# A recurrence's masks moved behind PSUM, half of a 31-tap convolution moved to GpSimd, and the input columns reordered, in a four-mixer decoder layer on one core

## The chip, the cores and the metric

The kernel runs on one core of a Trainium2 chip. The metric is the device time in microseconds (us). The engines are TensorE (PE, with its weight loads shown as PEld), VectorE (DVE), ScalarE (ACT), GpSimd (POOL) and SyncE (SP); SP only issues transfers here. Each engine works through its own instructions in order and waits on semaphores. All data is fp32. The large products are made of three products of split operands, the small ones of the recurrence are plain fp32.

## What is computed

One layer of a hybrid decoder for 512 prompt positions and 8 streams of 4 new positions, 544 columns in all. Cut to what matters:

```python
def run_trunk(x, states, W):                      # DEPTH = 1
    x = x + 0.5 * rms(swiglu(rms(x), ffn1))
    y = token_mixing(rms(x))
    x = x + rms(y)
    x = x + 0.5 * rms(swiglu(rms(x), ffn2))

def token_mixing(h):
    pa, pb, pc, pd = split(h @ w_in)              # 1024 -> 768 + 512 + 896 + 256
    y_a = a_b * conv3(a_c * a_h)                  # A: three column pairs C, H, B
    b   = conv31(b_val * sigmoid(b_gate))         # B: depthwise, causal, width 31
    y_b = silu(layernorm(b + b_conv_b))
    y_c = rwkv7(pc)                               # C: delta-rule state, 4 heads x 64
    y_d = group_map(trailing_means(pd) - pd)      # D: windows 2, 4, 8, 16
    return concat(y_a, y_b, y_c, y_d) @ w_out
# rwkv7: S = S * w_t + (S @ -kk_t) (kk_t a_t)^T + v_t k_t^T ;  y_t = S r_t
# also returned: y and the last rows / states of every mixer (new_conv_a, new_conv_b, ...)
```

## The kernel before

Features lie on the 128 partitions, tokens on the free axis. The weights of the layer are 163 tiles of 128 output features: FFN1 88, the input projection 19, the output projection 8, and FFN2 the rest. For each tile SP loads a raw buffer (two of them, `load`, L263), ScalarE rounds it to the high part (`split_hi`, L269), VectorE takes the difference (`split_lo`, L274), and TensorE runs `product` (L290 to L292), 48 matmuls of 272 columns. A load waits until the tile two before it has been split.

**The input projection** (`mixer_pe`, `mixer_act`, `mixer_dve`) runs over m. In step m VectorE first splits tile m, then takes tile m - 2 out of PSUM (`leave`, L1459 to L1469), then does what hangs on that tile. TensorE's tile m waits for the split of tile m and for `leave` of tile m - 2. `IN_TILES` sets the order of the 19 tiles: seven of mixer C, then AC0, AC1 (C columns of A), DD0, DD1 (D), AH0, AH1, AB0, AB1 (A), BV0, BV1 (values of B), BG0, BG1 (gates of B). After BG0 and BG1 ScalarE takes a sigmoid (L1322) and VectorE multiplies it in (`glu`, L1492). AH0 and AH1 are followed by the three-tap convolution (L1504 to L1508). `pool_means` (L1434 to L1437, 16 instructions) comes at m = 16, wherever the D columns are; the running sums that it reads are made by GpSimd (L684 to L690) once DD1 is out. In steps m = 12 and 13 VectorE forms six products for mixer C (L1548 to L1553).

**SyncE's queue** (`mixer_sp`) holds the 19 input loads, then nine small stores of states: `o_shift`, four of `o_a` after a wait on `au` (both AH tiles are out), four of `o_d`; behind them the loads of the first output-projection tiles (`w_out`). In steps m = 19 and 20 VectorE splits `w_out` tiles 0 and 1 before it takes out input tiles 17 and 18, and TensorE starts the recurrence when tile 18 is out.

**The recurrence** (`wkv_pe`, `wkv_act`, `wkv_dve`) goes through four blocks t of 128 positions, two head pairs p each, in 20 numbered stages. Stages 3 to 13 invert a unit triangular matrix by levels l = 0 to 5: the part of the matrix that belongs to a level is cut out by GpSimd (`nlv`, L700, a mask constant `lev`), TensorE multiplies it by the inverse so far (L762), ScalarE copies the result (`xx`, L862), TensorE multiplies again (L770, L771), and VectorE adds it to the inverse and its transpose (`tt_`, L926). After each level VectorE calls `fill`, which does one tap, every sixth time two, of the 31-tap convolution for both halves of mixer B (`conv`, L1423, L1424), 124 instructions. `beside(t, s)` hangs other work on stage s by the table `BESIDE`: splits of finished outputs (y0 to y3) and of weights (w2, w3) in block 1, the 8 short streams (q0 to q8) in block 2, mixer B's layernorm (b_mean, b_var, b_root) and the streams' states (x0 to x3, s0, s1) in block 3.

Of the kernel before, what the change touches and what calls it, by code (L numbers as in the profile page):

```python
# [30 lines left out]
P = 128  # L31
# [19 lines left out]
LORA, K0, K1, R0, R1, V0, V1, AC0, AC1, DD0, DD1, AH0, AH1, AB0, AB1, BV0, BV1, BG0, BG1 = range(19)  # L51
IN_TILES = (16, 12, 13, 10, 11, 14, 15, 4, 5, 17, 18, 0, 1, 2, 3, 6, 7, 8, 9)
# [31 lines left out]
def constants():  # L84
# [8 lines left out]
    for n, b in enumerate(LEVELS):  # L93
        c[:, CCOL["lev"] + n * P:][:, :P] = (s // (2 * b) == t // (2 * b)) & (s // b != t // b) & (s < t)
# [9 lines left out]
    s, t = s[:32], t[:, :32]  # L104
    c[:32, CCOL["smask"]:][:, :32] = (s // NT == t // NT) & (s < t)
# [5 lines left out]
def program(nc, a, o):  # L111

    with ExitStack() as ctx:
# [540 lines left out]

        def mixer_pool(pool):
# [36 lines left out]
            for t in range(4):  # L692
                for l in range(6):
                    for p in range(2):
                        pool.wait_ge(S("r2"), 2 * t + p + 1)
                        if l >= 2:
                            wait_job(pool, t, 2 * l, p)
                        elif t:
                            wait_job(pool, t - 1, 10 + 2 * l, p)
                        pool.tensor_tensor(nlv[:, l % 2, p], nrb[:, p, :, 0],  # L700
                                           C_("lev", k=l * P).unsqueeze(1).to_broadcast([P, 2, P]), MUL
                                           ).then_inc(S("lev"), 1)
                    if (t, l) == (2, 3):
# [23 lines left out]
        def wkv_pe(pe, t, beside):  # L727
# [21 lines left out]
            for p in range(2):  # L749
                b = job(3, p)  # L750
                pe.wait_ge(S("lev"), t * 12 + p + 1)
                for h in range(2):
                    last = pe.matmul(b[:, P * h:P * h + P], nlv[:, 0, p, h], ident, start=True, stop=True)
                last.then_inc(S("job"), 1)
            beside(t, 3)
            for l in range(1, 6):
                for p in range(2):
                    b = job(2 + 2 * l, p)
                    pe.wait_ge(S("lev"), t * 12 + 2 * l + p + 1)
# [77 lines left out]
        def wkv_act(act, t, beside):  # L837
# [14 lines left out]
            for s in range(4):  # L852
                beside(t, s)
            for l in range(1, 6):
                for p in range(2):
                    s = 2 + 2 * l
                    b = done(s, p)
                    if l > 1:
                        wait_job(act, t, s - 1, p)
                    elif t:  # L860
                        wait_job(act, t - 1, 13, p)
                    act.activation(xx[:, p], b[:, 0:2 * P].rearrange("p (h c) -> p h c", h=2), ACT.Copy).then_inc(S(f"r{s}"), 1)  # L862
# [26 lines left out]
        def wkv_dve(dve, t, fill, beside):  # L889
# [8 lines left out]
            for h in range(2):  # L898
                for p in range(2):
                    b = done(1 + h, p)  # L900
                    if t:
                        wait_job(dve, t - 1, 19, p)
                        dve.wait_ge(S("lev"), (t - 1) * 12 + 10 + p + 1)
                    dve.tensor_tensor(nak[:, p, h].rearrange("p w k c -> p w (k c)"), b.rearrange("p (w c) -> p w c", w=2), mask, MUL  # L904
                                      ).then_inc(S(f"r{1 + h}"), 1)
                if h:
                    fill()
            for s in range(3):
                beside(t, s)
# [845 lines left out]
```

## Time and profile before

| | us |
|---|---|
| runs of the kernel | 1294.04, 1296.12, 1298.65; median 1296.12 |
| profiled execution, span from first to last instruction | 1293.3 |
| input projection, 445 to 579.9 | 134.9 |
| recurrence, 579.9 to 787.0 | 207.1 |
| PE busy | 1201.6 (93%) |
| DVE busy | 635.5 (49%) |
| ACT busy | 324.1 (25%) |
| POOL busy | 91.0 (7%) |

Beside its span no time of the profiled execution on its own is given; its span is 2.8 us below the median of the runs, so that differences are worked out in the span's time and laid on the median. All times of the trace count from the span's start. The share of TensorE is an average: in the input projection it is held up for single waits, in the recurrence it works in a chain with ScalarE and VectorE.

### The profile page before, as it was taken

To read this page: it belongs to the slowest core of one execution; us is meant where nothing else is said; L and a number is where in the kernel's file an instruction comes from. 1 tells how busy PE (TensorE), PEld (TensorE's weight loads), DVE (VectorE), ACT (ScalarE), POOL (GpSimd) and SP (SyncE) were. 2 spreads that over 40 slices of the span, in tenths; PEclk is the share of its full clock that TensorE was granted. 3 is DMA by queue.
4 is the path that set the end of the run, shared out by engine and by line. 5 is a ranking of instruction groups with operands and counts; after the bars stand their busy time and mean duration, and the time that the engine had idled before them with its cause. 6 is when DMAs were issued, how large, how long until landed. Compare 5 with 4: busy or idle time off the path is not lost. (4 is left out here: it accounts for less than half of the span.)

```text
span 1293.3 us, 22199 instructions
## 1 busy us (share of the span) xinstructions
PE 1201.6 (93%) x9206; PEld 1158.4 (90%) x9206; DVE 635.5 (49%) x944; ACT 324.1 (25%) x480; POOL 91.0 (7%) x94
## 2 busy tenths in 40 slices
PE   6999999999999699898789899969999999999993
PEld 6999999999998699897667768959999999999993
DVE  4443334333344858949876622465433334333445
ACT  5321121211213434122222211224121122112121
POOL 0000000000000400202311300040000000000002
PEclk9999999999999699998999867969999999999997
DMA  6322232222223022191010000303222223223211
GB/s 224 99 98 77 86 98 66 96 83 86 92 66 97 17 66 84 54 96 28 1 33 2 1 1 1 100 17 99 67 96 84 88 89 97 82 81 99 74 56 69
DMA packets 34365, 92.11 MB, mean 71 GB/s; under 512 B 10496, under 2 KB 10880, under 8 KB 34176
## 3 DMA queue, kind: packets, MB, share of 16 engines
q1 hardware_dynamic: 32576, 87.26, 23.5%
q10 hardware_dynamic: 1728, 3.99, 0.8%
q8 instruction: 44, 0.72, 0.2%
q14 instruction: 17, 0.14, 0.0%
HBM read 87.95 MB, written 3.28 MB: 71 GB/s over the span
## 5 line engine op out<-in xcount | busy, mean ns | idle before, releaser
L290 PE MATMUL ps<-xh,wh 128*128 128x272 f32 x1840 | 544.4, 296 | 37.0 <-DVE xl L382 31.1
L292 PE MATMUL ps<-xh,wl 128*128 128x272 f32 x1840 | 538.8, 293 | 0.0
L291 PE MATMUL ps<-xl,wh 128*128 128x272 f32 x1840 | 536.2, 291 | 0.0
L290 PEld LDWEIGHTS ps<-xh,wh 128*128 128x128 f32 x1840 | 352.7, 192 | 43.1 <-issue 18.3
L291 PEld LDWEIGHTS ps<-xl,wh 128*128 128x128 f32 x1840 | 353.8, 192 | 0.2
L292 PEld LDWEIGHTS ps<-xh,wl 128*128 128x128 f32 x1840 | 352.8, 192 | 0.0
L269 ACT ACTIVATE wh<-raw 128x1024 fp32r<-128x1024 f32 (+1 forms) x163 | 167.7, 1033 | 353.3 <-PE ps L292 266.5
L274 DVE TENSOR_TENSOR wl<-raw,wh 128x1024 fp32r<-128x1024 f32 (+1 forms) x163 | 190.9, 1193 | 51.8 <-ACT wh L269 51.6
L292 PE MATMUL ps<-hh,wl 128*128 128x272 f32 x704 | 202.8, 288 | 0.0
L290 PE MATMUL ps<-hh,wh 128*128 128x272 f32 x704 | 202.7, 288 | 0.0
L291 PE MATMUL ps<-hl,wh 128*128 128x272 f32 x704 | 202.1, 287 | 0.0
L497 DVE TENSOR_TENSOR h<-silu,ps 128x544 f32<-128x544 f32 x44 | 31.7, 721 | 213.7 <-PE ps L292 211.3
L291 PEld LDWEIGHTS ps<-hl,wh 128*128 128x128 f32 x704 | 132.6, 188 | 0.0
L292 PEld LDWEIGHTS ps<-hh,wl 128*128 128x128 f32 x704 | 132.3, 188 | 0.0
L290 PEld LDWEIGHTS ps<-hh,wh 128*128 128x128 f32 x704 | 132.2, 188 | 0.0
L401 POOL TENSOR_TENSOR x<-x,tb 128x544 f32<-128x544 f32 x21 | 36.9, 1766 | 957.2 <-DVE tb L421 548.0
L486 ACT ACTIVATE silu<-silu 128x544 f32<-128x544 f32 x44 | 29.0, 659 | 235.7 <-DVE silu L493 235.7
L493 DVE TENSOR_TENSOR silu<-ps,rb 128x544 f32<-128x544 f32 x44 | 31.9, 725 | 85.0 <-PE ps L292 76.2
L514 DVE TENSOR_TENSOR f<-ps,f 128x544 f32<-128x544 f32 x32 | 23.2, 725 | 89.1 <-PE ps L292 89.1
L700 POOL TENSOR_TENSOR nlv<-nak,con 128x256 f32<-128x256 f32 x48 | 40.8, 870 | 160.5 <-DVE nak L904 118.9
L1423 DVE SCALAR_TENSOR_TENSOR mixf<-zb,par,mixf 128x512 f32<-128x512 f32 x60 | 51.6, 860 | 0.0
L762 PE MATMUL ps<-tt,nlv 128*128 128x128 f32 x160 | 28.9, 325 | 15.4 <-DVE tt L926 7.5
(281 smaller groups left out, 942.3 us busy)
## 6 DMA issues: line engine op xcount, KB each, us to landing
raw<-in_w_gu SPq DMA_DIRECT2D x88, 512.0 KB, 3.7
raw<-in_w_d SPq DMA_DIRECT2D x32, 512.0 KB, 3.5
raw<-in_w_in SPq DMA_DIRECT2D x19, 512.0 KB, 3.6
raw<-in_w_d SPq DMA_DIRECT2D x16, 384.0 KB, 3.1
raw<-in_w_out SPq DMA_DIRECT2D x8, 512.0 KB, 3.7
x<-in_x ACTq DMA_DIRECT2D x8, 272.0 KB, 6.6
out_y<-x SPq DMA_DIRECT2D x8, 272.0 KB, 2.1
con<-in_con ACTq DMA_DIRECT2D x1, 1062.5 KB, 9.1
```

Source lines behind the costliest of these rows:

```text
L269: act.activation(wh[:, s % 4, 0:k, :], raw[:, s % RAW, 0:k, :], ACT.Copy).then_inc(S("w_hi"), 1 + skip)
L274: dve.tensor_tensor(wl[:, s % 4, 0:k, :], raw[:, s % RAW, 0:k, :], wh[:, s % 4, 0:k, :].bitcast(F32), SUB).then_inc(S("w_lo"), 1 + skip)
L290: pe.matmul(out[:, n], wh[:, s, j], right_h[:, j, col], start=opens and j == order[0], stop=False)
L291: pe.matmul(out[:, n], wh[:, s, j], right_l[:, j, col], start=False, stop=False)
L292: last = pe.matmul(out[:, n], wl[:, s, j], right_h[:, j, col], start=False, stop=closes and j == order[-1])
L401: pool.tensor_tensor(x[:, k], x[:, k], tb3[:, k % 3] if n == 5 else tb[:, k % 2], ADD).then_inc(S("x_ready"), 1)
L486: act.activation(silu[:, s % 2], silu[:, s % 2], ACT.Silu).then_inc(S(f"silu{q}"), 1)
L493: dve.tensor_tensor(halves(silu[:, s % 2]), pair(2 * (s % 2)), halves(rb[:]), MUL).then_inc(S(f"gate{q}"), 1)
L497: dve.tensor_tensor(halves(h32[:, s % 2]), halves(silu[:, s % 2]), pair(2 * (s % 2) + 1), MUL).then_inc(S(f"h_mul{q}"), 1)
L700: pool.tensor_tensor(nlv[:, l % 2, p], nrb[:, p, :, 0], C_("lev", k=l * P).unsqueeze(1).to_broadcast([P, 2, P]), MUL).then_inc(S("lev"), 1)
L762: last = pe.matmul(b[:, P * h:P * h + P], nlv[:, l % 2, p, h], tt_[:, p, 0, h], start=True, stop=True)
L1423: dve.scalar_tensor_tensor(y1, z1, w, y1, MUL, ADD)
```

## The change

1. `IN_TILES` puts the tiles in the order C (7), DD0, DD1, BV0, BV1, BG0, BG1, AC0, AC1, AH0, AH1, AB0, AB1. What the steps m do at fixed m (pool_means at 16, the six products at 12 and 13) stays.
2. VectorE adds the identity to the masked matrix in place (`unit`), and makes level 0 of the inverse by one mask multiplication (`tt1`). TensorE multiplies by the whole matrix in each level, and VectorE cuts out the level on the way out of PSUM (`xx`); the mask constants now hold the identity too. ScalarE then copies the new inverse whole (`tt_`). GpSimd has no part in it any more.
3. VectorE's `fill` does half 0 of the 31-tap convolution only, a tap each time and two every third time, and is called seven times in a block instead of eight. Half 1 is done by GpSimd from `glu` on: for each of 30 taps a multiplication of 512 columns, one of 32, and an addition of 544.
4. The level masks of the short streams (`q_lev`) are applied by VectorE instead of GpSimd.
5. TensorE's mean of mixer B waits for both halves (`taps0`, `taps1`).

```diff
-LORA, K0, K1, R0, R1, V0, V1, AC0, AC1, DD0, DD1, AH0, AH1, AB0, AB1, BV0, BV1, BG0, BG1 = range(19)
+LORA, K0, K1, R0, R1, V0, V1, DD0, DD1, BV0, BV1, BG0, BG1, AC0, AC1, AH0, AH1, AB0, AB1 = range(19)
...
+            pool.wait_ge(S("pool_d"), 4)
+            pool.wait_ge(S("rk"), 2)
+            pool.wait_ge(S("glu"), 2)
+            tap(pool, 0, 1).then_inc(S("taps1"), 1)
+            for k in range(1, CONVB):
+                w = par[:, PCOL["bw"] + 2 * k + 1:PCOL["bw"] + 2 * k + 2]
+                z2 = zb[:, 1, 542:].rearrange("p (b c) -> p b c", c=34)[:, :, k:k + NT]
+                if k > 2:
+                    pool.wait_ge(S("taps1"), k - 1)
+                pool.tensor_scalar(tmp2[:, k % 2, 0:NP_], zb[:, 1, k:k + NP_], w, None, MUL)
+                pool.tensor_scalar(comp(tmp2[:, k % 2, DT]), z2, w, None, MUL).then_inc(S("scaled1"), 1)
+                pool.wait_ge(S("scaled1"), k)
+                pool.wait_ge(S("taps1"), k)
+                pool.tensor_tensor(yb[:, 1], yb[:, 1], tmp2[:, k % 2], ADD).then_inc(S("taps1"), 1)
...
-                        last = pe.matmul(b[:, P * h:P * h + P], nlv[:, l % 2, p, h], tt_[:, p, 0, h], start=True, stop=True)
+                        last = pe.matmul(b[:, P * h:P * h + P], nrb[:, p, h, 0], tt_[:, p, 0, h], start=True, stop=True)
...
             for l in range(1, 6):
                 for p in range(2):
-                    s = 2 + 2 * l
+                    s = 3 + 2 * l
                     b = done(s, p)
...
-                    act.activation(xx[:, p], b[:, 0:2 * P].rearrange("p (h c) -> p h c", h=2), ACT.Copy).then_inc(S(f"r{s}"), 1)
+                    k = 0 if l < 5 else 1
+                    act.activation(tt_[:, p, k:2].rearrange("p k h c -> p (k h c)"), b[:, 256 * k:512], ACT.Copy).then_inc(S(f"r{s}"), 1)
...
             for l in range(1, 6):
                 for p in range(2):
-                    s = 3 + 2 * l
+                    s = 2 + 2 * l
                     b = done(s, p)
...
-                    dve.tensor_tensor(both, b[:, 256 * k:512], both, ADD).then_inc(S(f"r{s}"), 1)
+                    dve.tensor_tensor(xx[:, p], b[:, 0:2 * P].rearrange("p (h c) -> p h c", h=2),
+                                      C_("lev", k=l * P).unsqueeze(1).to_broadcast([P, 2, P]), MUL).then_inc(S(f"r{s}"), 1)
                 fill()
...
+                fills += 1
+                for _ in range(2 if fills % 3 == 0 else 1):
+                    if taps < CONVB:
+                        if taps == 0:
+                            dve.wait_ge(S("glu"), 1)
+                        else:
+                            dve.wait_ge(S("taps0"), taps)
+                        tap(dve, taps, 0).then_inc(S("taps0"), 1)
+                        taps += 1
```

VectorE from the split of `w_out` tile 0 to the recurrence, before (L274 splits, L1469 takes a tile out, L1492 and L1494 are `glu`, L904 is the recurrence's first mask):

```order
L274 TENSOR_TENSOR wl<-raw,wh 128x1024 [waits w_hi]
L1469 TENSOR_TENSOR mixf<-ps,rb 128x544 [waits unit_done]
L1492 TENSOR_TENSOR zb<-zb,mixf 128x512 [waits pads,b_gate]
L1494 TENSOR_TENSOR zb<-zb,mixf 128x8x4
L274 TENSOR_TENSOR wl<-raw,wh 128x1024 [waits w_hi]
L1469 TENSOR_TENSOR mixf<-ps,rb 128x544 [waits unit_done]
L1492 TENSOR_TENSOR zb<-zb,mixf 128x512 [waits pads,b_gate]
L1494 TENSOR_TENSOR zb<-zb,mixf 128x8x4
L904 TENSOR_TENSOR nak<-ps,con 128x512 [waits job,out_r]
```

The same place on VectorE after the change, from AH1 on (L277 splits, L1457 and L1467 take AH1 and, with L1462, AB0 and AB1 out, L1502 to L1506 are its three taps):

```order
L1467 TENSOR_TENSOR ub<-ub,rb 128x8x4
L1502 TENSOR_SCALAR mixf<-ub,par 128x512 [waits in_dve]
...
L1506 SCALAR_TENSOR_TENSOR mixf<-ub,par,mixf 128x32
L277 TENSOR_TENSOR wl<-raw,wh 128x1024 [waits w_hi,dve_steps]
L1462 TENSOR_TENSOR mixf<-ps,mixf 128x544 [waits unit_done]
L1467 TENSOR_TENSOR mixf<-mixf,rb 128x544 [waits dve_steps]
L277 TENSOR_TENSOR wl<-raw,wh 128x1024 [waits w_hi]
L1462 TENSOR_TENSOR mixf<-ps,mixf 128x544 [waits unit_done]
L1467 TENSOR_TENSOR mixf<-mixf,rb 128x544 [waits dve_steps]
L914 TENSOR_TENSOR nak<-ps,con 128x512 [waits job,out_r]
```

AH1 stood six tiles before the end and stands two before it now; B's `glu` is gone from the end.

SyncE's queue is the same in both kernels; after the change `au`, for which the first `o_a` waits, is signalled four tiles later:

```order
L634 DMA out_o_a<-ub 128x2 [waits au]
L635 DMA out_o_a<-ub 128x8x2
L634 DMA out_o_a<-ub 128x2
L635 DMA out_o_a<-ub 128x8x2
L639 DMA out_o_d<-db 128x15 [waits in_dve]
L640 DMA out_o_d<-db 128x8x15
L639 DMA out_o_d<-db 128x15
L640 DMA out_o_d<-db 128x8x15
L266 DMA raw<-in_w_out 128x1024 [waits w_lo] x4
```

VectorE in two levels of the inverse in block 0, before (L926 adds to the inverse, the rest is `fill`):

```order
L926 TENSOR_TENSOR tt<-ps,tt 128x512 [waits r3,job] x2
L1423 SCALAR_TENSOR_TENSOR mixf<-zb,par,mixf 128x512 [waits taps]
L1424 SCALAR_TENSOR_TENSOR mixf<-zb,par,mixf 128x32
L1423 SCALAR_TENSOR_TENSOR mixf<-zb,par,mixf 128x512 [waits taps]
L1424 SCALAR_TENSOR_TENSOR mixf<-zb,par,mixf 128x32
L926 TENSOR_TENSOR tt<-ps,tt 128x512 [waits r5,job] x2
```

and after (L933 is the mask on leaving PSUM):

```order
L933 TENSOR_TENSOR xx<-ps,con 128x256 [waits job] x2
L667 SCALAR_TENSOR_TENSOR mixf<-zb,par,mixf 128x512 [waits taps0]
L668 SCALAR_TENSOR_TENSOR mixf<-zb,par,mixf 128x32
L933 TENSOR_TENSOR xx<-ps,con 128x256 [waits job] x2
L667 SCALAR_TENSOR_TENSOR mixf<-zb,par,mixf 128x512 [waits taps0]
L668 SCALAR_TENSOR_TENSOR mixf<-zb,par,mixf 128x32
L667 SCALAR_TENSOR_TENSOR mixf<-zb,par,mixf 128x512 [waits taps0]
L668 SCALAR_TENSOR_TENSOR mixf<-zb,par,mixf 128x32
L933 TENSOR_TENSOR xx<-ps,con 128x256 [waits job] x2
```

The instruction for which the next level waits is half as wide, and one tap of one half stands between two levels instead of one tap of both.

## Rows read from the trace of the kernel before

**Rows 1.** Stages: start:end and length, busy of each engine, PEclk (granted clock), DMA share, GB/s.

```profile
544.00:580.00 36.00, 33.78 (x249) 33.25 (x250) 20.52 (x42) 8.44 (x10) 0.00 (x0) 0.95 0.96 89
580.00:618.00 38.00, 32.43 (x241) 27.85 (x242) 30.84 (x62) 9.13 (x29) 9.64 (x12) 0.91 0.20 36
753.00:787.00 34.00, 33.68 (x224) 25.77 (x224) 2.41 (x10) 5.62 (x13) 0.00 (x0) 0.50 0.00 0
```

**Rows 2.** Timeline of PE: start, duration, instruction, in brackets the idle time before it.

```profile
534.19 0.36 PE L290 MATMUL ps<-xh,wh 128*128 128x272 f32 x1 [0.97 <-DVE ub L1469]
543.86 0.36 PE L290 MATMUL ps<-xh,wh 128*128 128x272 f32 x1 [3.38 <-DVE ub L1469]
569.65 2.00 PE L1252 MATMUL ps<-mixf,dwbd 128*128 128x272 f32 x8
579.91 0.33 PE L738 MATMUL ps<-con,v 128*128 128x128 f32 x1 [2.22 <-DVE mixf L1469]
```

**Rows 3.** Timelines of SP and ACT, DMA issues and a window's DMA share.

```profile
551.07 0.43 SPq L631 DMA_DIRECT2D out_o_a<-ub  x1
559.24 20.34 SPq L263 DMA_DIRECT2D raw<-in_w_out  x4
572.17 1.06 ACT L269 ACTIVATE wh<-raw 128x1024 fp32r<-128x1024 f32 x1 [17.18 <-DMA raw<-in_w_out]
...
raw<-in_w_out SPq DMA_DIRECT2D x3, 512.0 KB, 11.4
...
554.00:563.00 9.00, 9.00 (x74) 9.00 (x73) 6.83 (x19) 0.99 (x1) 0.00 (x0) 1.00 1.90 16
```

**Rows 4.** Timelines of DVE and POOL: like instructions beside GpSimd and alone.

```profile
521.16 0.72 DVE L1544 TENSOR_TENSOR bo<-ps,v 128x544 f32<-128x544 f32 x1 [0.19 <-PE ps L1244]
523.22 2.96 DVE L1549 TENSOR_TENSOR ar<-ar,bt 128x544 f32<-128x544 f32 x1
537.41 0.72 DVE L1549 TENSOR_TENSOR ar<-ar,bt 128x544 f32<-128x544 f32 x1
...
522.79 2.80 POOL L686 TENSOR_TENSOR d<-d 128x1352 f32<-128x1352 f32 x1
```

**Rows 5.** Timeline of DVE: AH0 leaves, pool_means begins, the next split.

```profile
533.18 0.86 DVE L1469 TENSOR_TENSOR ub<-ub,rb 128x272 f32<-128x272 f32 x3
...
553.09 0.72 DVE L1434 SCALAR_TENSOR_TENSOR mixf<-d,con,db 64x496 f32<-64x496 f32 x1
...
557.98 1.23 DVE L274 TENSOR_TENSOR wl<-raw,wh 128x1024 fp32r<-128x1024 f32 x1
```

**Rows 6.** Single lines: durations in ns, min/median/max, first and last start.

```profile
L401 POOL TENSOR_TENSOR x<-x,tb x21: 1325/1813/1822, 422.7 to 1288.4; 128x544 f32<-128x544 f32 x21
L666 POOL COPY zb<-stap x2: 387/388/388, 457.7 to 458.2; 128x240 f32<-128x240 f32 x2
L1423 DVE SCALAR_TENSOR_TENSOR mixf<-zb,par,mixf x60: 729/742/1266, 588.8 to 723.8; 128x512 f32<-128x512 f32 x60
```

**Rows 7.** One level of the inverse in block 0 (timelines), and a wide copy on ACT.

```profile
597.47 1.28 PE L762 MATMUL ps<-tt,nlv 128*128 128x128 f32 x8 [0.73 <-DVE tt L926]
598.19 0.38 ACT L862 ACTIVATE xx<-ps 128x256 f32<-128x256 f32 x1 [2.82 <-PE ps L762]
600.49 1.28 DVE L926 TENSOR_TENSOR tt<-ps,tt 128x512 f32<-128x512 f32 x2
...
L336 ACT ACTIVATE rb<-ps x6: 597/597/597, 31.0 to 1276.9; 128x512 f32<-128x512 f32 x6
```

**Rows 8.** Blocks 1 and 3: start of the first level on PE, last addition on DVE.

```profile
626.83 1.94 PE L762 MATMUL ps<-tt,nlv 128*128 128x128 f32 x8 [1.85 <-DVE tt L916]
...
741.80 0.74 DVE L926 TENSOR_TENSOR tt<-ps,tt 128x256 f32<-128x256 f32 x2
```

**Rows 9.** The same instructions of block 3 on PE at two clocks.

```profile
742.02 1.04 PE L1033 MATMUL ps<-qex,qtu 32*64 32x512 f32 x2 [0.64 <-DVE qex L1170]
...
755.70 1.96 PE L1033 MATMUL ps<-xx,qtu 32*64 32x512 f32 x2
```

More of the change, by code:

```diff
@@ L93, in constants @@
     for n, b in enumerate(LEVELS):
-        c[:, CCOL["lev"] + n * P:][:, :P] = (s // (2 * b) == t // (2 * b)) & (s // b != t // b) & (s < t)
+        near = (s // (2 * b) == t // (2 * b)) & (s // b != t // b)
+        c[:, CCOL["lev"] + n * P:][:, :P] = near & (s < t if n == 0 else s > t) | (s == t)
     col = np.arange(N)
@@ L104, in constants @@
     s, t = s[:32], t[:, :32]
+    for n in range(2):
+        c[:32, CCOL["slev"] + 32 * n:][:, :32] = (s // (2 << n) == t // (2 << n)) & (s >> n != t >> n) & (s < t)
     c[:32, CCOL["smask"]:][:, :32] = (s // NT == t // NT) & (s < t)
@@ L653, in mixer_sp, with tap @@
             sp.dma_start(o["o_ss"], s1t[:]).then_inc(S("out"), 16)
+        def tap(eng, k, p):
+            w = par[:, PCOL["bw"] + 2 * k + p:PCOL["bw"] + 2 * k + p + 1]
+            z1 = zb[:, p, k:k + NP_]
+            z2 = zb[:, p, 542:].rearrange("p (b c) -> p b c", c=34)[:, :, k:k + NT]
+            y1, y2 = yb[:, p, 0:NP_], comp(yb[:, p, DT])
+            if k == 0:
+                eng.tensor_scalar(y1, z1, w, par_("bb", p), MUL, ADD)
+                return eng.tensor_scalar(y2, z2, w, par_("bb", p), MUL, ADD)
+            eng.scalar_tensor_tensor(y1, z1, w, y1, MUL, ADD)
+            return eng.scalar_tensor_tensor(y2, z2, w, y2, MUL, ADD)
         def mixer_pool(pool):
@@ L750, in wkv_pe @@
                 b = job(3, p)
-                pe.wait_ge(S("lev"), t * 12 + p + 1)
+                pe.wait_ge(S("tt1"), 2 * t + p + 1)
                 for h in range(2):
-                    last = pe.matmul(b[:, P * h:P * h + P], nlv[:, 0, p, h], ident, start=True, stop=True)
+                    last = pe.transpose(b[:, P * h:P * h + P], tt_[:, p, 1, h], ident)
                 last.then_inc(S("job"), 1)
@@ L851, in wkv_act @@
                 act.activation(rhs[:, p, :, 0:C], b[:, 3 * P:].rearrange("p (h c) -> p h c", h=2), ACT.Copy).then_inc(S("r0"), 1)
-            for s in range(4):
+            for s in range(3):
                 beside(t, s)
+            for p in range(2):
+                b = done(3, p)
+                act.activation(tt_[:, p, 0], b[:, 0:2 * P].rearrange("p (h c) -> p h c", h=2), ACT.Copy).then_inc(S("r3"), 1)
+            beside(t, 3)
             for l in range(1, 6):
                 for p in range(2):
-                    s = 2 + 2 * l
+                    s = 3 + 2 * l
                     b = done(s, p)
[L858 to L861, printed above, removed]
-                    act.activation(xx[:, p], b[:, 0:2 * P].rearrange("p (h c) -> p h c", h=2), ACT.Copy).then_inc(S(f"r{s}"), 1)
+                    k = 0 if l < 5 else 1
+                    act.activation(tt_[:, p, k:2].rearrange("p k h c -> p (k h c)"), b[:, 256 * k:512], ACT.Copy).then_inc(S(f"r{s}"), 1)
                 beside(t, 2 + 2 * l)
@@ L1133, in q_dve @@
                     last.then_inc(S(step), 1)
+                if step == "q2":
+                    dve.wait_ge(S("q2"), p + 1)
+                    for k in range(2):
+                        last = dve.tensor_tensor(qnlv[0:NS, k, p], qnrb[0:NS, p, :, 0],
+                                                 C_("slev", NS, k * NS, NS).unsqueeze(1).to_broadcast([NS, 2, NS]), MUL)
+                    last.then_inc(S("q_lev"), 1)
                 if step == "q3":
@@ L1407, in shifted @@
                 dve.scalar_tensor_tensor(comp(dst[:, DT]), comp(t_[:, DT]), mu, four[:, :, 1:5], MUL, ADD).then_inc(S("xm"), 1)
-            def conv(k0, k1):
-                for k in range(k0, k1):
-                    for p in range(2):
-                        w = par[:, PCOL["bw"] + 2 * k + p:PCOL["bw"] + 2 * k + p + 1]
-                        z1 = zb[:, p, k:k + NP_]
-                        z2 = zb[:, p, 542:].rearrange("p (b c) -> p b c", c=34)[:, :, k:k + NT]
-                        y1, y2 = yb[:, p, 0:NP_], comp(yb[:, p, DT])
-                        if k == 0:
-                            dve.wait_ge(S("glu"), p + 1)
-                            dve.tensor_scalar(y1, z1, w, par_("bb", p), MUL, ADD)
-                            dve.tensor_scalar(y2, z2, w, par_("bb", p), MUL, ADD).then_inc(S("taps"), 1)
-                        else:
-                            dve.wait_ge(S("taps"), 2 * k + p - 1)
-                            dve.scalar_tensor_tensor(y1, z1, w, y1, MUL, ADD)
-                            dve.scalar_tensor_tensor(y2, z2, w, y2, MUL, ADD).then_inc(S("taps" if 2 * k + p < 61 else "conv"), 1)
             def pool_means():
```

59 lines of the change are left out of this document (17 added, 42 removed).

## The prediction

> **What bounds the kernel now.** The change touches only the mixer, so the stages were read first, then who TensorE waits for in each. In the input projection TensorE works nearly all the time; its waits are two on VectorE and one ahead of the recurrence [rows 2]. Behind the longest (3.38 us) the granted clock falls for a while: 0.95 of the full 2.4 GHz over 36 us, which is 1.8 us [rows 1]. In the recurrence TensorE is busy 85% of block 0 [rows 1] and gives way to VectorE: it stands 0.73 us ahead of a level, and the addition for it starts only at 600.49, when `fill` is done, though its first half could start near 599.8 [rows 7]. The third view is SyncE's queue. `w_out` tile 0 is issued at 559.24 and reaches ScalarE at 572.17; three such loads there take 11.4 us in the median [rows 3]. Ahead of them lie the small stores, and in 554 to 563 the transfer engines are busy (share 1.90) with only 16 GB/s [rows 3]. TensorE loses little by it now, since tile 18 ends at 577.7 (579.91 less 2.22) anyway [rows 2].
>
> **The new column order up to AH1.** The two waits on AH tiles vanish, for those tiles no longer collide with the six products of steps 12 and 13, and B's gates take their place: 0.97 + 3.38 + 1.8 = 6.1 us less. A tile takes 6.05 us (569.65 + 2.00 to 577.70 [rows 2]), so tile 16 ended near 563.6 and would now end at 557.5. Step 14 gives `glu` at about 540, and there GpSimd's convolution starts.
>
> **What GpSimd costs VectorE.** A VectorE instruction with both inputs in SBUF waits while GpSimd runs: the same product took 2.96 us beside a 2.80 us sum on GpSimd and 0.72 alone; one that reads PSUM took 0.72 beside it too [rows 4]. A tap with 0.74 in the median took up to 1.27 [rows 6], 0.53 more, beside sums of 256 columns. GpSimd's new chain holds three instructions a tap: 512 columns with one input (0.39 us for a copy of 240 columns [rows 6], so about 0.65), 32 columns (0.2), and a sum of 544 (1.33 alone, 1.81 beside VectorE [rows 6]). That is 2.2 us a tap alone, 3 to 3.5 in contention. I charge 0.45 us for each SBUF-only VectorE instruction between 540 and the recurrence (bounds: 0, if one-input instructions of GpSimd hold nobody, and 0.7). Step 16: tile 14 ends at 545.4, leaves at 546.3; `pool_means`, 4.9 us alone (553.09 to 557.98 [rows 5]), has 16 such instructions, +7.2: 558.4. Step 17: split 1.65, AH0 out 0.85 + 0.86 + 3 × 0.45 = 3.1 [rows 5]: 563.1, where TensorE should have begun tile 17 at 557.5, a new wait of 5.6 us. Then three taps, 2.5 + 6 × 0.45 = 5.2: 568.3. Step 18: split and AH1 out, 4.7: **573.0**. Without contention this would be 557.5 + 1.8 = 559.3.
>
> The Trainium skill ("SBUF — State Buffer", Who interferes with whom) has it that the one that issues second fully blocks until the other finishes, and that a VectorE instruction with at most one SBUF input outside the two-port modes isn't touched; [rows 4] agree in both. By that rule each of the 36 instructions waits out a whole GpSimd instruction, 0.7 us on the mean of the three, and the point moves from 573.0 to about 580.
>
> **The stores of `o_a`, and what is queued behind them.** SyncE waits on `au`, now signalled at 573.0, with four `o_a`, four `o_d` and the `w_out` loads behind it; before, it had been signalled before SyncE got there. From the first `o_a` to `w_out` 0 in ScalarE were 21.1 us (551.07 to 572.17 [rows 3]). The load was issued 3.6 us later than it could be, so the lag is 17.5 to 21.1; I take 20, since the issue itself stood and the stores in front are what takes the time: 593.0. Behind it come, all in VectorE's order, ScalarE's rounding 1.06, a split 1.65, AB0 out 1.9, a split 1.65, AB1 out 1.9 and a semaphore: 8.3, so the recurrence begins at **601.3 instead of 579.9, +21.4 us**. TensorE idles for some 20 us of it. Lower bound: no contention and the short lag, 559.3 + 17.5 + 6.5 = 583.3, +3.4. Upper: 0.7 for each instruction and the long lag, +31.
>
> The Trainium skill ("DMA: Bandwidth & Descriptors", Specifications) asks for at least 512 B a descriptor for line rate, with read-modify-write below; the 16 GB/s agree. It gives no price for these stores.
>
> **The recurrence.** A level alone: TensorE's first product to ScalarE's start 0.72 [rows 7]; with the mask of 0.4 on VectorE the next product starts at 1.28, two pairs take 1.8, and the copy of 512 columns 0.60 [rows 7], so the first pair's inverse is ready at 3.18 against 3.84 now. The former addition (0.68) would allow 3.22: what is gained is the half of the convolution, not the swap of engines. One tap (0.82, 1.9 in contention) fits behind the masks; two do when GpSimd is done. Head of a block: the masks on GpSimd and the queue behind `fill` go, four instructions of 0.33 and a copy come, -1.8 us (of the wait of 1.85 [rows 8]), -1.3 in block 0.
> - Block 0: -1.3 - 5 × 0.6, but in contention +1.8 (four SBUF-only instructions) and +1.7 (two taps in level 2): -1.
> - Block 1: ScalarE now copies the inverse first and only then rounds y0 to y3 (0.65) and w2 (1.0), and VectorE, which waits for these, has the next mask behind. That mask is 1.3 to 2.1 us late in each level, all that was gained: head -1.8, tail -1.1, y0 +0.9: -2.
> - Block 2: the streams' masks move to VectorE, +0.8: -1.8 - 2 = -3.7.
> - Block 3: the last level's mask now stands behind b_root's seven VectorE instructions (from 738.4 to 741.80 [rows 8]), where ScalarE's copy did not: -1.8 - 1.4 + 2.4 = -0.8.
>
> Together -7.5; bounds -15 (each level at its floor, no contention) and -2. GpSimd's 31 taps end near 640, long before the mean of block 3 (about 738), so that wait costs nothing up to 6 us a tap. 29 tap instructions less on VectorE elsewhere lie behind nothing that waits.
>
> **Sum.** +21.4 - 7.5 = +13.9 us on the span of 1293.3. Laid on the median of 1296.1: **1310 us**, slower by 1.1%. A measurement of this kernel can tell about 0.3% (3.9 us) from no change.
>
> **Rivals.**
> - *The stores are waited for, but VectorE isn't slowed before* (one-input instructions of GpSimd leave VectorE alone, or slip between). `au` at 559.3, the recurrence at 559.3 + 20 + 6.5 = 585.8, +5.9, the recurrence -10: -4.1, 1292. For it: VectorE's instructions of 32 columns can pass in a gap. Against: [rows 4, 6]. 0.13.
> - *Faster, by the recurrence*: the same, the stores drain faster with no load among them (+3.4) and the levels run at 3.2 us in all blocks (-13): -9.6, 1286.5. It decides if the lag behind `au` is under 15 us or the chain ahead of `au` under 565. For it: VectorE's load in the recurrence falls by 38 us. Against: blocks 1 and 3 as above. 0.07.
> - *The clock falls as well*: the 20 us of idle TensorE ahead of the recurrence and the new stop of 3 us ahead of x0 bring block 3's low clock forward. x0 to x2 took 1.04 us a pair at the full clock, x3 1.96 at half [rows 9]; nine pairs and what lies between cost +8, with the page's full blocking more: 1318 to 1328. For it: the low stretch at 0.50 [rows 1] begins only 11 us behind x0. 0.16.
> - *GpSimd is the bound*: a tap costs over 6 us, and b_mean waits. Over 1325. No row comes near it. 0.03.
>
> **How the numbers follow.** The forecast has 0.58 (1300 to 1318), the rivals as given, the rest lies between. The range of 8 in 10 takes in the first rival's edge and most of the clock's: 1293 to 1325. Slower by over 0.3%: 0.58 + 0.16 + 0.03 + 0.02 = 0.79; within 0.3%: 0.09; faster: 0.12.
>
> **What would show it.** Right: TensorE idle 15 to 25 us ahead of the first transpose, released by VectorE, VectorE by ScalarE, and ScalarE by the load of `w_out`; the `o_a` stores at about 573; `pool_means` at 10 us and more; GpSimd at 2.2 to 3.5 us a tap; levels at 3.2 us in block 0, no shorter in block 1 than now. Wrong: `w_out` 0 in ScalarE less than 15 us behind the first `o_a`, `pool_means` at 5 us beside GpSimd, or blocks 1 and 3 shorter by 4 us and more.

## The result: 26 us slower, from a late start behind SyncE's queue and from TensorE's clock behind x0

| | before | changed |
|---|---|---|
| runs, us | 1294.04 to 1298.65, median 1295.67 | 1319.88 to 1324.33, median 1322.06 |
| profiled execution, span | 1293.3 | 1318.1 |
| the recurrence begins | 579.9 | 593.7 |
| blocks 0, 1, 2 | 38.0, 45.1, 44.5 | 39.9, 46.1, 39.7 |
| block 3 up to x0 | 34.6 | 34.6 |
| x0 to the mean of mixer C | 45.0 | 55.3 |
| PE / DVE / POOL busy | 1201.6 / 635.5 / 91.0 | 1212.6 / 607.2 / 161.6 |

In the table x0 is the first of the twelve products of the streams' states (steps x0 to x3), and the mean of mixer C is TensorE's first product behind the recurrence.

The ratio is 1.0173, 95% interval 1.0121 to 1.0225. The span grew by 24.8 us: 13.8 ahead of the recurrence, 8.5 in it (1.9 + 1.0 - 4.8 + 0 + 10.3, rounded), 0.8 in the output projection and 1.8 in FFN2, where two traces of the kernel before also differ by 1.8.

The stages of the changed kernel (start:end and length, busy time of PE, PEld, DVE, ACT, POOL, granted clock, DMA share, GB/s), which answer to [rows 1]:

```profile
544.00:572.00 28.00, 27.36 (x211) 26.82 (x209) 23.19 (x45) 1.06 (x1) 27.41 (x22) 1.00 0.30 10
572.00:594.00 22.00, 0.28 (x2) 0.28 (x3) 6.60 (x6) 3.21 (x4) 21.50 (x19) 0.59 0.91 89
594.00:633.60 39.60, 34.38 (x236) 29.19 (x235) 25.47 (x42) 11.05 (x29) 38.68 (x34) 0.80 0.15 26
633.60:679.80 46.20, 36.30 (x255) 30.52 (x253) 25.96 (x48) 15.28 (x36) 17.66 (x15) 0.89 0.08 24
679.80:719.50 39.70, 36.34 (x326) 30.57 (x325) 20.73 (x64) 13.78 (x40) 0.00 (x0) 1.00 0.01 1
754.10:809.30 55.20, 54.85 (x273) 33.75 (x272) 8.95 (x30) 6.67 (x16) 0.00 (x0) 0.50 0.00 1
```

and the last stage in the kernel before:

```profile
742.00:787.10 45.10, 44.70 (x273) 30.41 (x273) 10.43 (x33) 6.39 (x15) 0.00 (x0) 0.62 0.00 1
```

Two rows carry the result. In 572 to 594 TensorE does nothing, while the transfer engines move 89 GB/s. In 754.1 to 809.3 it issues the same 273 products as before and is as busy, but at a mean clock of 0.50 instead of 0.62 of the full 2.4 GHz: in this trace of the kernel before the clock falls 11.7 us behind x0, in the changed one at x0. Whether the change is what moves that point is a question of its own; a second trace of the kernel before, below, has it 1.4 us behind x0.

The chain that ended last, in order of time, through the 22 us (start, length, what):

```profile
553.08 2.28 DVE wl L277
...
563.29 1.57 DVE ub L1467 x3
564.93 0.34 SPq L634
...
570.12 15.68 DMA raw<-in_w_out
585.83 1.06 ACT wh L272
586.99 1.91 DVE wl L277
...
592.10 1.57 DVE mixf L1467
593.72 1.97 PE ps L749 x8
```

This is the forecast chain link by link: `au` from VectorE, the stores, the load of `w_out` 0, ScalarE's rounding, VectorE's two splits with the last two tiles behind them, TensorE. The timeline of PE gives the wait, where [rows 2] had 2.22:

```profile
593.72 0.48 PE L749 MATMUL ps<-con,v 128*128 128x128 f32 x1 [22.36 <-DVE mixf L1467]
```

On both chips of the experiments the same kernel before ran at anything from 1296 to 1320 us, at mean clocks of 0.925 to 0.947, so that the experiments are read by the stages of their single traces, with the median of all their runs and the ratio of the fast ones (its 95% interval in brackets) beside them.

### The profile page after: what moved, and what is told of

Read it like the earlier page. It is cut to its first block, busy times and chain, and to the rows that moved or that the text cites. A ratio compares the mean times of both kernels' runs of the same rounds, so it can differ in the third digit from the quotient of the medians.

```text
span 1318.1 us, 22066 instructions
## 1 busy us (share of the span) xinstructions
PE 1212.6 (92%) x9190; PEld 1162.3 (88%) x9190; DVE 607.2 (46%) x886; ACT 333.7 (25%) x488; POOL 161.6 (12%) x134
## 4 chain that ended last, share of the span: by engine, by line
PE 87%; DVE 9%; DMA 1%; issue 1%; ACT 1%; ACTq 0%; SPq 0%; POOL 0%; DVEq 0%
PE ps L293 24%; PE ps L295 24%; PE ps L294 23%; DVE tb L424 2%; PE ps L781 2%; PE ps L780 1%; DMA raw<-in_w_out 1%; DVE xl L385 1%; PE ps L756 1%; PE ps L772 1%; PE ps L315 1%; PE ps L817 1%; PE ps L824 1%; PE ps L309 1%; DVE tb L416 1%
## 5 line engine op out<-in xcount | busy, mean ns | idle before, releaser
L277 DVE TENSOR_TENSOR wl<-raw,wh 128x1024 fp32r<-128x1024 f32 (+1 forms) x163 | 194.4, 1214 | 65.1 <-ACT wh L272 65.0
L716 POOL TENSOR_SCALAR mixf<-zb,par 128x512 f32<-128x512 f32 x30 | 53.1, 1769 | 0.0
L720 POOL TENSOR_TENSOR mixf<-mixf 128x544 f32<-128x544 f32 x30 | 44.0, 1467 | 2.5
L514 DVE COPY f<-ps 128x544 f32<-128x544 f32 x16 | 11.6, 725 | 64.0 <-PE ps L295 64.0
```

Source lines behind the costliest of these rows:

```text
L277: dve.tensor_tensor(wl[:, s % 4, 0:k, :], raw[:, s % RAW, 0:k, :], wh[:, s % 4, 0:k, :].bitcast(F32), SUB).then_inc(S("w_lo"), 1 + skip)
L716: pool.tensor_scalar(tmp2[:, k % 2, 0:NP_], zb[:, 1, k:k + NP_], w, None, MUL)
L720: pool.tensor_tensor(yb[:, 1], yb[:, 1], tmp2[:, k % 2], ADD).then_inc(S("taps1"), 1)
```

## Experiments

### The column order alone

```diff
-LORA, K0, K1, R0, R1, V0, V1, AC0, AC1, DD0, DD1, AH0, AH1, AB0, AB1, BV0, BV1, BG0, BG1 = range(19)
+LORA, K0, K1, R0, R1, V0, V1, DD0, DD1, BV0, BV1, BG0, BG1, AC0, AC1, AH0, AH1, AB0, AB1 = range(19)
```

> The kernel before with the new column order alone (C, D, B, A); masks, inverse and convolution stay as they were. Theory A (the late `au` and the stores in front of the `w_out` loads): VectorE isn't slowed by a convolution on GpSimd, so `au` comes at about 559 to 561, `w_out` 0 is in ScalarE some 20 us later (580), the recurrence begins at 586 to 589 instead of 579.9, and TensorE, idle for about 15 us, comes back at half clock: +7 to +9 for the start, +3 for the clock, about 1306. Theory B (the column order costs nothing by itself, the late start comes from GpSimd beside VectorE): start at 576 or earlier, 1290 to 1298.

Span 1317.1, median 1320.1 (before 1312.3), ratio 1.0042 (1.0002 to 1.0083). SP's and ACT's timelines:

```profile
558.87 0.34 SPq L631 DMA_DIRECT2D out_o_a<-ub  x1
...
581.54 1.06 ACT L269 ACTIVATE wh<-raw 128x1024 fp32r<-128x1024 f32 x1 [35.77 <-DMA raw<-in_w_out]
```

The recurrence begins at 587.91. Theory A stands for the start: against the first trace of before, the order costs 8.0 us of it with no convolution on GpSimd at all (4.6 us against the second trace, which starts at 583.3). Its total of 1306 was missed, because here too the clock falls 1.3 us behind x0 and the stretch from x0 takes 53.9 us. The lag from the first store to ScalarE is 22.7 us; with GpSimd `au` is at 564.9 instead of 558.9, and the start is 5.8 us later: that is the share of GpSimd's contention in the 13.8.

### The loads ahead of the wait

```diff
+            in_out(sp, DD1)
+                sp.dma_start(o["o_d"][:, i, 0:15], db[:, i, 512:527]).then_inc(S("out_r"), 16)
...
+            for m in range(2):
+                load(sp, MIX0, 0, OUT0 + m, a["w_out"][m], KD)
             sp.wait_ge(S("au"), 2)
...
-            in_out(sp, DD1)
-                sp.dma_start(o["o_d"][:, i, 0:15], db[:, i, 512:527]).then_inc(S("out_r"), 16)
...
-            for m in range(4):
+            for m in range(2, 4):
                 load(sp, MIX0, 0, OUT0 + m, a["w_out"][m], KD)
```

> The changed kernel with SyncE's queue in another order: o_shift and the four `o_d` behind the input loads, then `w_out` 0 and 1, then the wait on `au` with the four `o_a`, then `w_out` 2 and 3. Theory A (the loads are late because they stand behind the wait on `au` and behind the stores): `w_out` 0 is issued at about 555 and is in ScalarE within 4 to 6 us, TensorE's wait ahead of the recurrence falls from 22.4 to about 3 us, the recurrence begins at 573 to 576, and the half clock from 576 to 609 is gone: -18 to -20 and -3 to -4 for the clock, 1297 to 1301. Theory B (the load itself is slow there, whatever stands in front): `w_out` 0 takes over 10 us from its issue, start at 585 or later, over 1312. Theory C (the first mask of the recurrence waits for the stores of the states): start of the transposes at 574, but the first masks at 582 and later, about 1308.

```profile
555.81 8.93 SPq L266 DMA_DIRECT2D raw<-in_w_out  x2
...
559.31 1.06 ACT L272 ACTIVATE wh<-raw 128x1024 fp32r<-128x1024 f32 x1 [12.04 <-DMA raw<-in_w_out]
...
577.76 0.47 PE L751 MATMUL ps<-con,v 128*128 128x128 f32 x1 [4.17 <-DVE mixf L1469]
```

The load takes 3.5 us instead of 15.7, and the start moves by 16.0 us to 577.8; the span is 1301.1. That was the fastest of ten runs: they reach from 1302.9 to 1324.8 with a median of 1315.5 (ratio 1.0053, 0.9983 to 1.0123), so that in the median only some 6 us of the 16 arrive (the changed kernel has 1321.7 on this chip). Theory A stands for the load, and its start of 573 to 576 was missed by 2 us. The edit takes away both the wait on `au` and the stores in front of the load; their shares weren't separated. What is late now is VectorE's queue, which GpSimd holds up, since `w_out` 0 lies rounded from 560.4 and is split at 571.72 only. The first masks did not wait for the stores; ScalarE did, by about 1.4 us. The half clock behind the start shrank from 33 to 17 us, it did not go. From x0 it is 55.3 us again: mending the start does not move the fall of the clock there.

### The stop ahead of x0

In the changed kernel TensorE stands 3.06 us in block 3 for the mask of level 5, queued behind b_root's seven instructions. Was that what brought the clock down? One kernel takes the stop away:

```diff
-            if step == "b_root":
+            if step == "norm":
                 dve.wait_ge(S("b_spread"), 1)
...
                 q_dve(dve, BESIDE.get((t, s), "none"))
+                if (t, s) == (3, 12):
+                    q_dve(dve, "norm")
```

> The changed kernel; on VectorE in block 3 the three expansions for x0 stand ahead of the wait for b_root's spread and its four scalings behind the masks of level 5. Theory A (TensorE's stop of 3.06 us ahead of the last pair of products, followed by the thin products x0, makes the granted clock fall about 5 us after the stop instead of about 12 us behind x0): the stop shrinks under 0.7 us, the clock stays full until 10 us or more behind x0, block 3 goes from 89.8 us to 77 to 80, the whole to about 1310. Theory B (the clock in block 3 falls whatever that stop does): only the stop goes, 89.8 to about 87, the whole to about 1319.

and one adds a stop to the kernel before, by making x0's expansions three times:

```diff
+                for again in range(3 if nxt == 0 else 1):
+                    if again:
+                        last.then_inc(S("again"), 1)
+                        dve.wait_ge(S("again"), again)
```

> The kernel before, in which VectorE makes the three expansions for x0 three times instead of once: six instructions of 0.6 us, 3.7 us more ahead of x0 and of the last addition of the inverse, nothing else. Theory A (a stop ahead of x0 brings the low clock forward): TensorE stands 3 to 4.5 us ahead of x0, the granted clock falls within 5 us of it instead of 12, and the products behind run at half clock for 6 to 8 us longer: block 3 from 79.7 to 88 to 92, the whole +9 to +12, about 1306. Theory B (the clock doesn't depend on it): block 3 about 83.5, the whole +3.7, about 1300.

Block 3 up to x0 and from x0, first without the stop, then with the added one:

```profile
721.40:753.00 31.60, 27.81 (x187) 25.26 (x188) 15.64 (x35) 12.10 (x27) 0.00 (x0) 0.89 0.00 1
753.00:806.00 53.00, 52.62 (x272) 33.30 (x273) 9.73 (x31) 6.50 (x16) 0.00 (x0) 0.52 0.00 1
```

```profile
711.70:750.60 38.90, 28.69 (x192) 26.13 (x190) 26.66 (x45) 9.53 (x25) 9.89 (x12) 0.88 0.00 1
750.60:805.90 55.30, 54.89 (x273) 33.83 (x273) 10.53 (x33) 6.39 (x15) 0.00 (x0) 0.50 0.00 1
```

Without the stop the head is 3.0 us shorter, but the clock still falls 2.6 us behind x0 and the rest takes 53.0 (span 1312.2; ten runs from 1304.4 to 1335.4, median 1314.8; ratio 1.0073, 1.0015 to 1.0130). Theory A fails: the stop is worth its own 3 us and some 2 us of clock, not 10. With the added stop TensorE stands 4.47 us ahead of x0 and the clock falls before x0 (span 1312.1, median 1316.0, ratio 1.0080, 1.0034 to 1.0126); that looks like theory A, but the second trace of the kernel before, next, takes the force of that one trace away.

### Both kernels once more

> The changed kernel once more, unchanged, beside the kernel before on a chip on which the kernel before spread over three levels (1297 to 1301, 1308 to 1313, 1316 to 1320 us, at mean granted clocks of 0.946, 0.935 and 0.928). Theory A (the point in block 3 from which the clock is low differs from run to run, and the change makes the early one likelier): the changed kernel lies at 1318 to 1324 with few runs lower, the kernel before spread as it was, and the ratio of the medians is 1.005 to 1.012 instead of 1.017. Theory B (the change costs 26 us in any case): the changed kernel reaches 1340 in its slow runs and its runs lie 22 to 26 us above the runs of before of like clock.

> The kernel before once more, unchanged, for a trace of a run at another of its three levels. Theory A: everything up to x0 stands where it stood (recurrence from 579.9, blocks 0 to 2 within 1 us, x0 at 742), and the whole difference is in the time from x0 to the mean of mixer C, 45.0 us before: 53 to 56 us with the clock at half from x0 on or earlier, in a run of 1308 or more. Theory B: the difference is spread over the stages.

The changed kernel repeats: 1320.6 to 1322.4, x0 to the mean 55.3 us again; beside the spread of before its ratio is 1.0127 (1.0071 to 1.0183). That is theory A, with the ratio just above its range. So the changed kernel lies with little spread at the low clock, and the cost against the kernel before depends on where that one's clock falls. The kernel before, this time 1312.3 of span, head of block 3 and what follows x0:

```profile
714.60:749.60 35.00, 28.78 (x193) 26.24 (x192) 22.46 (x39) 9.53 (x25) 10.36 (x12) 0.90 0.00 1
749.60:803.50 53.90, 53.52 (x272) 33.44 (x273) 10.47 (x33) 6.40 (x15) 0.00 (x0) 0.51 0.00 1
```

An unchanged program, and the clock falls 1.4 us behind x0 instead of 11.7: +8.9 us there, +3.6 in block 0 (clock 0.79 instead of 0.91), +3.4 ahead of the recurrence, where TensorE's last tile ended 1.1 us later and its wait was 4.6 us instead of 2.2, which I had not expected. Theory A holds behind x0 and not ahead of it. The trace with the added stop is therefore no proof. Its ten runs say a little more: none is under 1312.9, while 10 of the 31 runs of before beside them are under 1302. The stop itself costs 3.9 us (38.9 for 35.0), so that it may well make the early fall likelier. For the changed kernel, two traces show the early fall, and 10 of 10 runs at a mean clock of 0.925 to 0.929, where the kernel before has 0.925 to 0.947, speak for it as the rule. What makes it the rule stays open.

### What makes the clock low there

```diff
-                pe.matmul(b9[hp[h], 0:NB * C], qtu[0:NS, p, h, 0:C], ex3[h][2][0:NS], start=True, stop=True)
-                pe.matmul(out, qbkv[0:NS, p, 1, C * h:C * h + C], ex3[h][0][0:NS], start=True, stop=False)
-                pe.matmul(out, qbkv[0:NS, p, 2, C * h:C * h + C], ex3[h][1][0:NS], start=False, stop=False).then_inc(S("ex_used"), 1)
+                pe.matmul(b9, bt[:, p, 0:P], v[:, p, 0:512], start=True, stop=True)
+                pe.matmul(b10, bt[:, p, 0:P], v[:, p, 0:512], start=h == 0, stop=False)
+                pe.matmul(b10, bt[:, p, 0:P], v[:, p, 0:512], start=False, stop=False).then_inc(S("ex_used"), 1)
```

> The changed kernel with the twelve products x0 to x3 over 128 rows and 128 columns of the array instead of 32 and 64, on other data, with as many columns moved and the same waits; it leaves out the streams' final states, so that they and mixer C's later outputs of the streams aren't the reference's. Theory A (the granted clock falls there because these products, though they keep TensorE busy, use a small part of the array): the clock stays full through x0 to x3, x0 to the mean of mixer C takes 43 to 46 us instead of 55.3, the whole is 1308 to 1312. Theory B (it falls from what came before x0 and stays for the small products of the recurrence): 53 to 56 us as now, 1320 to 1322.

PE's timeline in the changed kernel, and then with the dense products; the form is rows*columns of the array:

```profile
755.82 1.91 PE L1042 MATMUL ps<-mixf,qbkv 32*64 32x512 f32 x2
...
759.36 2.08 PE L797 MATMUL ps<-rhs,tt 128*128 128x128 f32 x8
```

```profile
760.10 1.02 PE L1042 MATMUL ps<-v,bt 128*128 128x512 f32 x2
...
761.82 1.05 PE L797 MATMUL ps<-rhs,tt 128*128 128x128 f32 x8
```

```profile
758.90:791.60 32.70, 32.32 (x274) 23.08 (x273) 8.57 (x29) 6.63 (x16) 0.00 (x0) 0.92 0.00 1
```

Theory A stands, by more than was asked: as many products, as busy an engine, the 3.06 us stop still ahead of them, and the stretch takes 32.7 us instead of 55.3 at a clock of 0.92 instead of 0.50. The clock falls 27.9 us behind x0 instead of just ahead of it. The median is 1297.7, 24 us under the changed kernel (1321.7, on another chip), ratio to before on its own chip 0.9934 (0.9887 to 0.9981), though the start was as late as ever (596.5). The kernel before, too, pays for these twelve products: 45.0 at best. Two things were changed at once, the part of the array and the data (seven of eight factors on the expanded side are zeros), and which of them counts is open. Nor does the run say why the same twelve products bring the fall at x0 in one trace and 11.7 us behind it in another.

### The swap, and GpSimd's half

The swap alone takes the changed kernel back to the old order and its taps to VectorE:

```diff
-            pool.wait_ge(S("glu"), 2)
-            tap(pool, 0, 1).then_inc(S("taps1"), 1)
...
-                        tap(dve, taps, 0).then_inc(S("taps0"), 1)
+                        for p in range(2):
...
+                            tap(dve, taps, p).then_inc(S(f"taps{p}"), 1)
```

> The old column order and no convolution on GpSimd: only the masks on leaving PSUM, the copy by ScalarE and seven fills a block, each with a tap of both halves (two in every third). Theory A (what the prediction had: the swap of engines gains next to nothing, the half convolution does): the recurrence begins at 580, the levels keep 3.7 to 3.9 us, block 2 stays at 43 to 45 us. Rival B (the swap is the gain, since the wide addition and GpSimd's masks leave VectorE's chain): levels at 3.2 to 3.4 us, block 2 at 39.7 to 41 us.

The other takes back the order only (`LORA` to `BG1` and `IN_TILES` as in the kernel before).

> The changed kernel with the old column order: the swap and GpSimd's half of the convolution, which begins when the last gate is out, near 577. Theory A (the start is set by the column order, the recurrence by the swap): start at 580 to 581, blocks 38 to 40, 46, 39.7 to 41 and 89.8 us, a span of 1301 to 1304, as the swap alone. Theory B (GpSimd's half is what shortens the recurrence): 5 us or more under the run of the swap alone, 1296 or less.

Blocks 0, 1 and 2 of the swap alone, then with GpSimd's half of the convolution, both in the old order:

```profile
580.80:619.00 38.20, 34.06 (x237) 28.92 (x237) 24.62 (x62) 11.67 (x30) 0.00 (x0) 0.82 0.20 36
619.00:663.50 44.50, 35.81 (x254) 29.98 (x254) 28.76 (x66) 15.15 (x36) 0.00 (x0) 0.88 0.08 25
663.50:705.40 41.90, 37.76 (x325) 31.81 (x326) 28.35 (x84) 13.80 (x40) 0.00 (x0) 0.96 0.01 1
```

```profile
581.20:617.90 36.70, 32.35 (x236) 27.65 (x236) 26.03 (x44) 11.68 (x30) 34.25 (x30) 0.86 0.22 37
617.90:666.40 48.50, 38.68 (x254) 33.10 (x252) 30.34 (x48) 15.27 (x36) 47.42 (x40) 0.82 0.07 23
666.40:709.70 43.30, 38.56 (x327) 32.19 (x324) 26.53 (x64) 13.80 (x40) 27.97 (x24) 0.92 0.00 1
```

The swap alone: 124.6 us for three blocks against 127.6 (before) and 131.2 (before, second trace), with all taps still on VectorE. The prediction's sentence that the half convolution is the gain and not the swap is wrong as it stands; rival B was nearer, though its 39.7 to 41 us for block 2 were not reached (41.9). The half convolution has its share where GpSimd is done: in the changed kernel block 2 takes 39.7 us, 2.2 less, at a clock of 1.00 for 0.96. While GpSimd works, it costs: with its half the three blocks take 128.5 us, 4 us more than the swap alone, in block 1 above all. The second run's theory A holds for its start (581.2) and misses blocks 1 and 2 and the span (1308.4); its theory B is refuted. These are one trace each, on two chips, and two traces of the kernel before differ by 3.6 us in these blocks; the medians, 1304.3 and 1311.3, point the same way. From x0 to the mean the two take 55.3 and 55.2 us. The early fall comes without the new order, and the run of the order alone had it without the swap, so neither part is its only cause. In these traces it takes back what the swap gains: ratio 0.9998 (0.9958 to 1.0038), and 1.0052 (0.9996 to 1.0108) with GpSimd.

### Versions with both mends

The first is the changed kernel with the two edits above, the loads ahead of the wait and the norms behind the mask.

> The changed kernel with both mends: `w_out` 0 and 1 ahead of the wait on `au`, and in block 3 the expansions ahead of the wait for b_root and its scalings behind the masks of level 5. By the stages of the two single runs: the recurrence begins at 576 to 578, blocks 39, 46, 39.7 and 84.7 us, the recurrence 209 to 210, a span of about 1295 where the clock falls early and 1285 where it falls late; that is 12 to 20 us under the kernel before at a like clock, a ratio of 0.985 to 0.995. Rival (the clock takes it back: TensorE is idle in other places and the low stretches grow): 1.000 or above.

The second has one line more:

```diff
             pool.wait_ge(S("glu"), 2)
+            in_out(pool, NIN - 1)
```

> The changed kernel with both mends, and GpSimd's convolution held until the last input tile is out. Theory A (GpSimd beside VectorE delayed `au` from 558.9, where it stands with the column order alone, to 564.9, and the queue of VectorE with it): `au` at 559, TensorE's last input product ends at 570.7, the recurrence begins at 572.5 to 574 instead of 578.5; GpSimd's taps end at 680 to 690, ahead of their use near 715, and lengthen block 2 by up to 2 us. Span 1286 to 1293 where the clock falls early, less where it falls late. Theory B (the queue of VectorE is late by its own work): start at 577 or later.

The third has both mends and, as the swap alone, no convolution on GpSimd.

> The same with no convolution on GpSimd: VectorE does the taps of both halves, as in the run of the swap alone. Theory A (in the recurrence GpSimd's half is worth what VectorE would need for it, which lies mostly behind TensorE's products): start at 572.5 to 574; blocks 0 and 1 at 38 and 44.5 us, 1 to 2 us shorter than with GpSimd at work, block 2 at 41.9, 2.2 us longer; the sum within 2 us of the run with GpSimd late. Theory B (the half convolution is the gain, as the prediction had it): 5 us or more longer in blocks 0 to 2.

The first ran at 1290.8, 1306.2 and four times near 1319 (median 1318.6, before 1305.9); its profile has a span of 1304.4, start 578.5, block 1 at 54.8 us with five short stretches at half clock, block 3 at 84.5. That misses its forecast of 46 for block 1, and the rival (the clock takes it back) came true. With GpSimd held back until the last tile is out the start is 573.4, as theory A had it, the median 1296.1 and the ratio 0.9943 (0.9898 to 0.9987). Blocks 1 and 2 with GpSimd late, then without GpSimd:

```profile
608.20:659.70 51.50, 39.73 (x254) 34.02 (x253) 31.38 (x48) 15.27 (x36) 50.34 (x43) 0.80 0.07 21
659.70:704.80 45.10, 38.83 (x326) 32.45 (x325) 26.66 (x64) 13.80 (x40) 24.66 (x21) 0.92 0.00 1
```

```profile
607.50:652.00 44.50, 35.92 (x255) 30.21 (x253) 28.78 (x66) 15.15 (x36) 0.00 (x0) 0.88 0.08 25
652.00:693.80 41.80, 37.65 (x326) 31.72 (x324) 28.36 (x84) 13.80 (x40) 0.00 (x0) 0.96 0.01 1
```

Without GpSimd both are shorter, by 10.3 us together, with VectorE less busy in block 1 although it does twice the taps; part of it is the clock (0.80 and 0.88, 0.92 and 0.96), and the two parts weren't separated. My expectation of "within 2 us" was wrong. Theory B is refuted: the half convolution on GpSimd is a loss here. That last kernel (new order, swap, both mends, all taps on VectorE) beats both: three runs at 1277.7 and three near 1289, median 1283.1, ratio to before 0.9818 (0.9741 to 0.9896). The trace is of one of the first three: its recurrence runs from 573.1 to 769.7, 196.6 us instead of 207.1, and the clock falls 12 us behind x0, not at it, so that 8.2 us of its lead over the trace with GpSimd late lie in the stretch from x0 (44.9 and 53.1 us).

## Where the prediction was right and where not

The time lies in the range and on the forecast side, 12 us above the likeliest value, in the interval of the rival *the clock falls as well* (1318 to 1328). That it lies so near is in part luck, for the errors had opposite signs: the start came 7.6 us earlier than forecast, the recurrence up to x0 gained 1.9 us instead of 7.5, the stretch from x0 took 10.3 us more for nothing forecast, and what follows took 2.6 more.

- **The new column order up to AH1.** Right: both waits gone, TensorE ended at 571.4, 6.3 us earlier (6.1 forecast). Without GpSimd `au` came at 558.9 (559.3 forecast).
- **What GpSimd costs VectorE.** Too dear: `au` at 564.9 for 573.0. `pool_means` took 7.0 us (546.13 to 553.08) for 12.1, and TensorE's new wait of 5.6 us ahead of tile 17 isn't there. The failed step is the flat 0.45 us for each instruction. From the start of `pool_means` to the first store the changed kernel takes 18.8 us and the order alone 13.4 (545.42 to 558.87). The 5.4 us more are what GpSimd costs: 0.18 for each of the 30 instructions without PSUM there. The rows show who is held up, and by what:

```profile
547.76 0.74 DVE L1432 SCALAR_TENSOR_TENSOR mixf<-d,con,db 64x496 f32<-64x496 f32 x1
...
549.00 1.89 DVE L1432 SCALAR_TENSOR_TENSOR mixf<-d,con,db 64x496 f32<-64x496 f32 x1
```

```profile
546.28 2.00 POOL L716 TENSOR_SCALAR mixf<-zb,par 128x512 f32<-128x512 f32 x1
548.26 0.66 POOL L717 TENSOR_SCALAR mixf<-zb,par 128x32 f32<-128x32 f32 x1
549.01 1.36 POOL L720 TENSOR_TENSOR mixf<-mixf 128x544 f32<-128x544 f32 x1
```

  Beside GpSimd's multiplication with one input the instruction takes 0.74, as alone, and GpSimd is the slower one (2.00; 1.56 alone). Beside its sum of two inputs it takes 1.89 and ends 0.5 us after the sum. The multiplication isn't free either: beside its first part the 32-column instruction at 546.77 took 0.67 (0.25 alone) and the tap at 558.95 took 1.14 (0.75 alone), but none waited out a whole one. By the Trainium skill ("SBUF — State Buffer", Who interferes with whom), a VectorE instruction with two SBUF inputs contends with any instruction of GpSimd that reads SBUF, and the point would have been about 580: the runs bear it out for GpSimd's sum and speak against a full wait for its one-input instructions.
- **GpSimd's rate.** 3.3 us a tap alone (1.56, 0.37 and 1.33 with gaps) for the 2.2 that I forecast: 512 columns took 1.56, not the 0.65 scaled from the copy in [rows 6]. The chain ended at 651.7 instead of 640, too early to matter, as argued.
- **The stores.** Right: 20.9 us from the first store to ScalarE for 20, 7.9 to TensorE for 8.3. The start, 593.7 for 601.3, is off by what `au` is.
- **The recurrence.** Block 2 -4.8 for -3.7 and the head of block 3 0 for -0.8: right; a level of 3.18 us at full clock in block 0 (618.85 less 615.67, 3.2 forecast), and 4.6 for the one before it, with two taps. Block 0 +1.9 for -1: half clock until 609 after 22 us of idle TensorE, named only in the rival. Block 1 +1.0 for -2. Against the second trace of before the whole recurrence is 4.5 us shorter (215.6 and 220.1), for 7.5 forecast.
- **From x0 on.** +10.3 for 0: the failed step. The sum took the clock of [rows 1] over unchanged and left its fall to a rival at 0.16. The rival's price (+8) was near. Its cause, the idle TensorE ahead of the recurrence and the stop ahead of x0, isn't borne out: with one taken away the stretch still takes 55.3 us, with the other 53.0, with both 52.7. What the runs show in its place is that the fall comes 11.7 or 1.4 us behind x0 in one and the same kernel before, and that with dense products in place of the twelve it comes 27.9 us behind x0 and the stretch takes 32.7 us. Why it is early in both traces of the changed kernel stays open.
- **Faster, by the recurrence.** Wrong as a rival for this kernel, but its parts, an unhindered `au` and short levels, are what the last version has.

## What to carry to other kernels

Before an item of work is moved later, read who else stands behind its signal in each in-order queue: four small stores waited 14 us longer and took the first weight tile with them, and two loads ahead of the wait made the next stage start 16 us earlier, though the median of the runs fell by 6 only. A vector operation moved to GpSimd isn't free if its form there needs a sum of two SBUF inputs; try the move with VectorE doing it all before believing it. Where products use a quarter of the rows and half of the columns, look at the granted clock behind them before counting any gain elsewhere: here it took back 10 us, and gave 23 with dense products on other data.

## What the runs showed of the hardware

- The granted clock stood at 0.50 for 55 us with TensorE busy 54.85 of 55.20 us (products of 32*64 among them), and at 0.92 with products of 128*128 on dense data in their place, busy 32.32 of 32.70.
- Where the clock falls isn't fixed by the program: 11.7 and 1.4 us behind x0 in two traces of one kernel, 45.0 and 53.9 us for the same products.
- A load of 512 KB took 15.7 us from its issue to ScalarE right behind eight small stores, and 3.5 us with four of them 12 us ahead and four behind it.
- GpSimd's one-input multiplication of 512 columns took 1.56 us alone and up to 2.54 beside VectorE, whose two-input instructions beside it took 0.74, as alone, or some 0.4 more than alone; beside its sum of 544 columns (1.33 alone) a tap of 0.74 took up to 1.90.
